# A mixture-of-experts loop with a fixed schedule: one block of 128 slots for each expert, one block shared by every four, and the rest in a loop

## The chip, the cores and the metric

One Trainium2 chip, one of its cores. The metric is device time in microseconds (us) of one launch; every time below is in us unless marked ns. All arithmetic is float32.

## The reference

One layer of a hybrid encoder on 1024 tokens of width 1024: RMSNorm, an input projection, grouped-query attention and a state-space branch, a gated merge, a mixture of experts, a gated per-layer embedding and a last RMSNorm. The change is in the mixture of experts. Its core:

```python
scores = sigmoid(xf @ w_router)                     # 64 experts, 8 chosen for each token
...
def expert_step(acc, ew):
    wg, wu, wd, g = ew                              # 1024x128, 1024x128, 128x1024
    hid = jax.nn.silu(xf @ wg) * (xf @ wu)
    return acc + (hid * g[:, None]) @ wd, None
...
ple_gate = jax.nn.sigmoid(rmsnorm(h, g_ple) @ w_ple_gate)
h = h + ple_gate * (p @ w_ple_proj)
return rmsnorm(h, g_final)
```

The 1024 x 8 = 8192 (token, expert) pairs are unevenly spread: on these inputs 30 of the 64 experts have more than 128 tokens, 7 more than 160, and the largest has 174.

## The kernel before, in words

Five engines run programs of their own and meet at semaphores; each is written out by hand in the order in which it runs (functions under `@block.sync`, `gpsimd`, `scalar`, `vector` and `tensor`). Up to the router all stages are unrolled. There the scores of all tokens are turned, by VectorE, into a table: each chosen pair gets a destination row `DEST`, which is block x 128 + slot. An expert owns as many blocks of 128 slots as it needs (at least one), so the number of blocks is known only at run time; on these inputs it is 94. Two one-hot matrices for each tile of tokens (`blk_one`, L1324, scaled by ScalarE into `blk_hot`, and `slot_hot`, L1328) are multiplied on TensorE (`fill_slots`) into `tab`, which holds for each block (column) and slot (partition) the token's number. `rows` holds each block's expert and its place in the ring of weights, and `ends` each expert's last block and the number of rounds. Meanwhile TensorE computes the shared expert (`shared_gate_up`, `shared_down`).

Then the loop over blocks ("steps"), t = 0, 1, ..., in rounds of two with buffers b = 0 and 1, run by all five engines:

- GpSimd (POOL): `gather(t, b)` copies a column of `tab` to indices (L458) and issues an indirect DMA of the 128 token rows `hn_rows` into `xg` (L462); rows of empty slots are skipped. `store_y(t, b)` (L470) writes the 128 result rows to `y_rows`. Both go through the queue called q0 in the profile.
- SyncE (SP): loads the 64 experts' weights (1.57 MB each: gate and up, interleaved, then down) into the ring `wexp` of four slots (L409). Before each load it waits until the expert that had the slot is done (`y_made`); after each it waits until the load before has landed and tells TensorE so (`w_ready`, L413). Once every four experts it also loads a sixteenth of the gate weight `wpg` (L404). All this is queue q1.
- TensorE (PE): `turn_x(t+1)` transposes the gathered rows (L1816, 8 of 128x128), `turn_h(t-1)` the hidden rows (L1837), `gate_up(t)` multiplies by gate and up (L1828, 8 matmuls of 256 columns), `down(t-1)` by down (L1847, 2 of 512 columns), in that order. Expert and slot are read from `rows` into registers. A float32 matmul shows as two records in the profile, except for transposes.
- ScalarE (ACT, all its operations at L520) copies half of the transposed rows, does silu, and copies half of the result; VectorE (DVE) copies the other halves (L1375, L1394), multiplies (L1381) and copies the transposed hidden rows (L1388). PSUM banks 0 and 1 hold transposed rows, 2 and 3 gate and up of two steps, 4 the hidden rows, 5 and 6 the result.

After the loop every token's eight result rows are gathered and summed with their gates (`gather_pairs`, `sum_pairs`), and the embedding's gate is computed (L1913 to L1915, the weight split in two parts) and multiplied with a projection of `p` (L1901), tile by tile.

Of the kernel before, what the change touches and what calls it, by code (L numbers as in the profile page):

```python
# [16 lines left out]
F32 = mybir.dt.float32  # L17
# [31 lines left out]
MAXB = P  # L49
AHEAD = 3  # L50
SKIP = 4096
RING = 4
# [55 lines left out]
def build(nc, A, out):  # L108
# [29 lines left out]
    with ctx:  # L138
# [105 lines left out]
        ends = sb("ends", [P, E + 2], I32)  # L244
# [4 lines left out]
        wsg = sb("wsg", [P, NC, 2, SH])  # L249
        wsd = sb("wsd", [P, 2, D])  # L250
        h1u = sb("h1u", [P, 2, D])
# [13 lines left out]
        cnt = sb("cnt", [P, 6, E])  # L265

        shT = sb("shT", [P, 2, T])
        shs = sb("shs", [P, 2, HALF])
        h1t = sb("h1t", [P, 2, D])
        h1p = [h1t, h1u]  # L270
        free_to(moe_from)
        wpg = sb("wpg", [P, NC, D])
# [5 lines left out]
        h2t = sb("h2t", [P, 4, D])  # L278
        pg = sb("pg", [P, 2, D])
        pT = sb("pT", [P, 2, T])  # L280
        yhigh = sb("yhigh", [P, D])
# [5 lines left out]
        ylow = nc.alloc_sbuf_tensor_at("ylow", [P, 2 * TOPK - 4, D], F32, offset=at["wexp"])  # L287
        ypair = [ylow[:, n, :] for n in range(2 * TOPK - 4)] + [lp[:, n, :] for n in range(3)] + [yhigh[:]]

        hp_hi, hp_lo = split_over("hp_hi", "xgT", [P, 2, NC, P]), split_over("hp_lo", "xg", [P, 2, NC, P])  # L290
        wpg_hi, wpg_lo = split_over("wpg_hi", "xnT", [P, NC, D]), split_over("wpg_lo", "wpg", [P, NC, D])
# [7 lines left out]
        def _(sp_):  # L299
# [75 lines left out]
            for e in range(RING):  # L375
                dma(wexp[:, e, :], A["w_exp"][e]).then_inc(S(f"ld_w{e}"), 16)
# [21 lines left out]
            for i in range(4):  # L398
                dma(h2t[:, i, :], h2_tiles[i]).then_inc(S(f"ld_e{i}"), 16)
            wpg_parts = wpg[:].rearrange("p c n -> p (c n)").rearrange("p (q n) -> p q n", q=E // RING)  # L400
            dma(wpg_parts[:, 0, :], A["w_ple_gate"][0]).then_inc(S("ld_last"), 16)
# [390 lines left out]
        def _(dve):  # L792
# [591 lines left out]
            def take_h(t, b, early=False):  # L1384
                dve.wait_ge(S("hT_ready"), t + 1)
                if not early:
                    dve.wait_ge(S("y_made"), t)
# [611 lines left out]
```

## Time and profile before

| | |
|---|---|
| median of 3 runs | 1846.26 us (1841.37 to 1848.30) |
| the profiled execution, own time | 1844.5 us |
| its span (first to last instruction) | 1842.7 us |
| TensorE busy / VectorE / ScalarE / GpSimd | 92% / 44% / 23% / 14% of the span |
| mean granted TensorE clock | 0.951 of full speed |
| moved by DMA | 318.39 MB |

The span is one core's, so it is nearly the launch's own time. The busy share is a mean over stages. How long one matmul is shown says how long it was under way, not how far apart two of them are, since they overlap; distances come from the starts. An idle time is put down to what ended it.

### The profile page before, as it was taken

Reading aid. Unit: us, or ns where it says so; the run is one execution under the profiler, and the core shown is the slowest. Engines: PE = TensorE matmul, PEld = TensorE weight load, DVE = VectorE, ACT = ScalarE, POOL = GpSimd, SP = SyncE. Lnnn points to the kernel's source line nnn. Section 1 sums busy time; section 2 is a strip of 40 time slices with the busy share of each in tenths; the row PEclk is TensorE's granted clock in tenths of the full one; section 3 lists DMA queues with packets and bytes.
Section 4 is the critical chain, followed back from the end, with each engine's and each line's share of the span. In section 5 each row is a group of like instructions: output and inputs, shape, how many; then the busy total and the mean of one; then the engine's idle time right before and its main releaser. Section 6 shows DMA issues by size and latency. Waiting matters only on the chain.

```text
span 1842.7 us, 21799 instructions
## 1 busy us (share of the span) xinstructions
PE 1691.7 (92%) x6581; PEld 1132.8 (61%) x6582; DVE 807.7 (44%) x1336; ACT 426.6 (23%) x756; POOL 259.0 (14%) x368
## 2 busy tenths in 40 slices
PE   6998979999999999899897899999899999992997
PEld 5765844444466667545543577777677777761665
DVE  6569495666532121011387222222222222226785
ACT  3111152333331111011111122222122222223434
POOL 0000010000000000000000122222222222225540
PEclk9989588999999999999899999999999999995999
DMA  5692000000030100222421898788978888857881
GB/s 226 254 399 100 0 0 1 1 0 32 0 108 32 63 32 32 91 103 92 171 125 69 330 332 287 271 273 275 352 262 312 324 284 288 312 185 254 287 302 47
DMA packets 75027, 318.39 MB, mean 173 GB/s; under 512 B 14113, under 2 KB 16481, under 8 KB 65377
## 3 DMA queue, kind: packets, MB, share of 16 engines
q1 hardware_dynamic: 30192, 167.74, 26.1%
q0 software_dynamic: 36576, 116.42, 16.9%
q10 hardware_dynamic: 8208, 33.55, 4.6%
q8 instruction: 32, 0.52, 0.1%
q14 instruction: 19, 0.15, 0.0%
HBM read 233.75 MB, written 99.61 MB: 181 GB/s over the span
## 4 chain that ended last, share of the span: by engine, by line
PE 71%; issue 14%; DVE 7%; DMA 5%; POOL 1%; ACT 1%; SPq 0%; POOLq 0%; DVEq 0%; ACTq 0%
PE psum L1828 18%; PE psum L1847 8%; PE psum L1728 6%; PE psum L1653 6%; PE psum L1691 5%; PE psum L1816 4%; PE psum L1705 3%; PE psum L1707 3%; PE psum L1706 3%; PE psum L1765 3%; DVE h2t L1446 3%; PE psum L1639 2%; PE psum L1669 2%; DMA xg<-hn_rows,idx 2%; PE psum L1670 2%
## 5 line engine op out<-in xcount | busy, mean ns | idle before, releaser
L1828 PE MATMUL psum<-wexp,xgT 128*128 x1504 | 353.2, 388 | 16.7 <-DVE xgT L1375 7.0
L1828 PEld LDWEIGHTS psum<-wexp,xgT 128*128 128x128 f32 x1504 | 280.9, 192 | 69.7 <-issue 31.5
L520 ACT ACTIVATE lp<-psum 128x128 f32<-128x128 f32 (+1 forms) x188 | 82.2, 438 | 456.3 <-PE psum L1828 316.3
L1847 PE MATMUL psum<-wexp,lp 128*128 x376 | 176.8, 592 | 1.1 <-DVE lp L1388 1.1
L1381 DVE TENSOR_TENSOR lp<-lp,psum 128x128 f32<-128x128 f32 x94 | 27.1, 288 | 317.8 <-ACT lp L520 317.8
L1653 PE MATMUL psum<-pexp,vaug 128*128 128x512 f32 x256 | 132.1, 597 | 0.0
L1816 PEld LDWEIGHTS psum<-const,xg 128*128 128x128 f32 x752 | 87.6, 141 | 62.0 <-issue 59.8
L1728 PE MATMUL psum<-wout,mergedT 128*128 128x512 f32 x256 | 114.4, 606 | 5.2 <-DMA wout<-in_w_out 5.2
L1394 DVE COPY lp<-psum 128x512 f32<-128x512 f32 x94 | 65.0, 692 | 110.5 <-PE psum L1847 110.5
L520 ACT ACTIVATE pexp<-psum 128x512 f32<-128x512 f32 x128 | 76.4, 597 | 157.5 <-PE psum L1670 157.5
L462 POOL DMA_INDIRECT xg<-hn_rows,idx x96 | 98.8, 1030 | 83.7 <-POOL idx L458 83.7
L797 DVE TENSOR_TENSOR sg<-sg,psum 128x512 f32<-128x512 f32 x32 | 20.6, 684 | 201.5 <-ACT sg L520 201.5
L1816 PE MATMUL psum<-const,xg 128*128 128x128 f32 x752 | 97.9, 273 | 11.7 <-DMA xg<-hn_rows,idx 8.5
L1705 PE MATMUL psum<-xh,wh 128*128 128x512 f32 x256 | 106.0, 414 | 0.0
L470 POOL DMA_DIRECT2D y_rows<-lp x94 | 53.7, 572 | 371.1 <-DVE lp L1394 192.8
L1091 DVE TENSOR_REDUCE smax<-psum 128x1 f32<-128x1024 f32 x64 | 78.0, 1224 | 61.7 <-PE psum L1639 61.7
L1847 PEld LDWEIGHTS psum<-wexp,lp 128*128 128x128 f32 x376 | 71.4, 190 | 51.4 <-issue 46.6
L1707 PE MATMUL psum<-xl,wh 128*128 128x512 f32 x256 | 99.9, 390 | 0.0
L1706 PE MATMUL psum<-xh,wl 128*128 128x512 f32 x256 | 99.7, 389 | 0.0
L449 POOL MEMSET tab<- 128x3 f32 x1 | 0.1, 100 | 643.5 <-ACT xnT L520 643.5
L1728 PEld LDWEIGHTS psum<-wout,mergedT 128*128 128x128 f32 x256 | 49.2, 194 | 65.4 <-issue 65.4
L1669 PE MATMUL psum<-QA,KA 128*128 128x512 f32 x128 | 83.2, 650 | 2.2 <-DMA QB<-smaxT 2.2
(274 smaller groups left out, 2460.3 us busy)
## 6 DMA issues: line engine op xcount, KB each, us to landing
wexp<-in_w_exp SPq DMA_DIRECT2D x64, 1536.0 KB, 8.3
y_rows<-lp POOLq DMA_DIRECT2D x94, 512.0 KB, 7.4
y_rows<-const ACTq DMA_DIRECT2D x1, 32768.0 KB, 89.2
wm<-in_w_merge SPq DMA_DIRECT2D x8, 1408.0 KB, 6.0
htile<-in_x SPq DMA_DIRECT2D x8, 512.0 KB, 3.6
h_rows<-htile SPq DMA_DIRECT2D x8, 512.0 KB, 2.6
hn_rows<-hntile SPq DMA_DIRECT2D x8, 512.0 KB, 2.6
h2t<-h_rows SPq DMA_DIRECT2D x8, 512.0 KB, 10.0
```

Of the source, the lines that this page charges most:

```text
L462: pool_.indirect_dma_start(xg[:, b, :], None, hn_rows, bass.IndirectOffsetOnAxis(idx[:, b:b + 1], 0), bounds_check=T - 1, oob_is_err=False ...
L520: return nc.scalar.activation(out_, in_, func, **kw)
L1653: ins = mm(psum[:, 6 + (2 * h + qh) % 2, :], vaug[:, j, h // REP, at:at + 2 * HD], pexp[:, n % 3, :], start=(j == 0), stop=(j == NT - 1))
L1669: mm(o, KA[:, h // REP, keys], QA[:, h, cols], start=True, stop=False)
L1691: mm(psum[:, 4 * (n % 2) + k, :], wm[f_ % 2][:, at + c, :], src[:, c, cols], start=(c == 0), stop=(c == count - 1))
L1705: mm(o, w_hi, xh[:, c, cols], start=(c == 0), stop=False)
L1706: mm(o, w_lo, xh[:, c, cols], start=False, stop=False)
L1707: ins = mm(o, w_hi, xl[:, c, cols], start=False, stop=(c == NC - 1))
L1728: ins = mm(psum[:, 2 * (i % 2) + nh, :], mergedT[:, c, P * i:P * i + P], wout[:, c, HALF * nh:HALF * nh + HALF], start=(c == 0), stop=(c = ...
L1816: ins = tr(psum[:, c // 4, P * (c % 4):P * (c % 4) + P], xg[:, b, P * c:P * c + P], ident)
L1828: ins = mm(psum[:, 2 + b, 0:2 * F], xgT[:, b, c, :], wexp[:, bass.ds(slot, 1), 2 * F * c:2 * F * c + 2 * F].rearrange("p a n -> p (a n)"), ...
L1847: ins = mm(psum[:, 5 + nh, :], hidT[:, b, :], wexp[:, bass.ds(slot, 1), at:at + HALF].rearrange("p a n -> p (a n)"), start=True, stop=True)
```

## The change

The schedule of the experts becomes fixed. Experts form 16 teams of four. A team has five steps: one block of 128 slots for each expert's first 128 tokens, and one shared block whose four quarters of 32 slots take tokens 129 to 160 of each of the four. These 80 steps (`MAIN`) are unrolled. Tokens from 161 on go to further blocks, which a loop runs in rounds of four (`LOOP`), at least one round; their expert is still read from `rows`. In a shared step every gate, up and down product is four matmuls with 32 columns of the array each, one for each expert's weights.

The ring has eight slots for weights. Its second half lies where the shared expert's weights and rows were (`wsg`, `wsd`, `h1u`, `h1t`, `shT` now share that place), so experts 4 to 7 load after the shared expert. Loads no longer wait for each other: the four slots of a team are freed together, by the `y_made` of its shared step. The gate weight `wpg` gets its place in the ring and loads after step 80. TensorE does two steps' gate and up, then for each of the two: transpose of hidden rows, transpose of gathered rows of two steps on, down. `tab` has 144 columns. The last tile's projection is done before its gate.

```diff
-MAXB = P
-AHEAD = 3
+SIDE = 32
+TEAM = 4
+MAIN = E + E // TEAM
+FULL = SLOTS + SIDE
+MAXB = MAIN + T * TOPK // SLOTS
+AHEAD = 4
...
-RING = 4
+RING = 8
+LOOP = 4
...
-        wsg = sb("wsg", [P, NC, 2, SH])
+        slot_size = (NC * 2 * F + D) * mybir.dt.size(F32)
+        wsg = nc.alloc_sbuf_tensor_at("wsg", [P, NC, 2, SH], F32, offset=at["wexp"] + LOOP * slot_size)
...
             sp_.wait_ge(S("ends_ready"), 1)
-            for e in range(RING - 1):
-                sp_.wait_ge(S(f"ld_w{e}"), 16)
-                sp_.nop().then_inc(S("w_ready"), 1)
+            for e in range(LOOP, RING):
+                dma(wexp[:, e, :], A["w_exp"][e]).then_inc(S(f"ld_w{e}"), 16)
...
-            with sp_.Fori(1, E // RING) as q:
-
-                dma(wpg_parts[:, bass.ds(q, 1), :].rearrange("p a n -> p (a n)"),
-                    A["w_ple_gate"][bass.ds(q, 1)].rearrange("q p n -> p (q n)")).then_inc(S("ld_last"), 16)
-                for r in range(RING):
-                    last = sp_.value_load(ends[0:1, bass.ds(RING * q + (r - RING), 1)], min_val=0, max_val=MAXB)
-                    sp_.wait_ge(S("y_made"), last + 1)
-                    dma(wexp[:, r, :], A["w_exp"][bass.ds(RING * q + r, 1)].rearrange("e p n -> p (e n)"))\
-                        .then_inc(S(f"ld_w{r}"), 16)
-                    k = (r - 1) % RING
-                    sp_.wait_ge(S(f"ld_w{k}"), 16 * q + (16 if r >= 1 else 0))
-                    sp_.nop().then_inc(S("w_ready"), 1)
...
+            for e in range(RING, E):
+                last = (TEAM + 1) * ((e - RING) // TEAM) + TEAM
+                sp_.wait_ge(S("y_made"), last + 1)
+                dma(wexp[:, e % RING, :], A["w_exp"][e]).then_inc(S(f"ld_w{e % RING}"), 16)
...
+            sp_.wait_ge(S("y_made"), MAIN - TEAM - 1)
+            for k in range(LOOP):
+                load_extra(k, k)
+            sp_.wait_ge(S("y_made"), MAIN)
+            for q in range(2 * NC):
+                dma(wpg[:, q // 2, HALF * (q % 2):HALF * (q % 2) + HALF], A["w_ple_gate"][q])                    .then_inc(S("ld_last"), 16)
+            rounds = sp_.value_load(ends[0:1, 0:1], min_val=1, max_val=(MAXB - MAIN) // LOOP)
+            with sp_.Fori(1, rounds) as m:
+                for k in range(LOOP):
+                    sp_.wait_ge(S("y_made"), LOOP * m + (MAIN + k + 1 - LOOP))
+                    load_extra(LOOP * m + k, k)
...
+            sp_.wait_ge(S("moe_done"), 1)
+            dma(h2t[3], h2_tiles[3]).then_inc(S("ld_e3"), 16)
...
+            for t in range(MAIN):
+                pool_.wait_ge(S("xt_ready"), t + 3)
+                gather(t + 4, t % 2)
+                store_y(t, t % 2)
...
-                v.tensor_tensor(blk_one[:], bcast(const[:, C_IOTA:C_IOTA + MAXB], 1, TOPK),
+                v.tensor_tensor(blk_one[:], bcast(iota[:], 1, TOPK),
...
-            def gate_up(t, b, early=False):
-                expert = pe.value_load(rows[0:1, bass.ds(t, 1)], min_val=0, max_val=E - 1)
-                slot = pe.value_load(rows[1:2, bass.ds(t, 1)], min_val=0, max_val=RING - 1)
-                pe.wait_ge(S("w_ready"), expert + 1)
+            def gate_up(t, b, weights, early=False):
+
                 pe.wait_ge(S("xa"), t + 1)
                 pe.wait_ge(S("xd"), t + 1)
                 if not early:
                     pe.wait_ge(S("hid_ready"), t - 1)
+                n = SLOTS // len(weights)
                 for c in range(NC):
-                    ins = mm(psum[:, 2 + b, 0:2 * F], xgT[:, b, c, :],
-                             wexp[:, bass.ds(slot, 1), 2 * F * c:2 * F * c + 2 * F].rearrange("p a n -> p (a n)"),
-                             start=(c == 0), stop=(c == NC - 1))
+                    for q, slot in enumerate(weights):
+                        own_rows = slice(n * q, n * q + n)
+                        ins = mm(psum[own_rows, 2 + b, 0:2 * F], xgT[:, b, c, own_rows],
+                                 wexp[:, slot, 2 * F * c:2 * F * c + 2 * F], start=(c == 0), stop=(c == NC - 1))
...
+            for t in range(0, MAIN, 2):
+                weights = []
                 for k in range(2):
-                    t = 2 * m + (1 + k)
-                    turn_x(t + 1, k, m + 1)
-                    turn_h(t - 1, k)
-                    gate_up(t, (1 + k) % 2)
-                    down(t - 1, k)
...
+                    weights.append(weights_of(t + k))
+                    gate_up(t + k, k, weights[k], t == 0)
+                for k in range(2):
+                    turn_h(t + k, k)
+                    turn_x(t + 2 + k, k, t // 2 + 1)
+                    down(t + k, k, weights[k], t == 0)
...
+                if i == NT - 1:
+                    pe.wait_ge(S("split_lo"), GATE_SPLITS + NC + 2 * i + 2)
+                    project_p(i, 0)
```

Two places where the order of instructions shows it. First SP's queue, the loads of weights. Before, in the loop (one load of four; `ends` is the table of last blocks, `in_w_exp` the weights in memory):

```order
L407 ISA [waits ld_w3]
L407 TENSOR_LOAD ends
L407 ISA x2
L408 REGISTER_ALU
L409 ISA [waits y_made]
L409 DMA wexp<-in_w_exp 128x3072
```

After, from the end of the shared expert on:

```order
L403 DMA wexp<-in_w_exp 128x3072 [waits ends_ready,st_h21,st_h20]
L403 DMA wexp<-in_w_exp 128x3072 x3
L404 DMA gfin<-in_g_final 128x1024
L405 DMA gplec<-in_g_ple 128x8x1
L407 DMA wpp<-in_w_ple_proj 128x2x1024
L408 DMA ptok<-in_p 128x8x256
L410 DMA h2pre<-h_rows 128x1024 x3
L414 DMA wexp<-in_w_exp 128x3072 [waits y_made] x56
```

Between a load and the next one no wait for a landing (`ld_w...`) is left; the waits for `y_made` name the same value for each four.

Second TensorE around a shared step (L1837 transposes gathered rows, L1856 hidden rows, L1850 is gate and up, L1868 down). Before, in a step of the loop, from the transposes to the first of eight matmuls of gate and up:

```order
L1816 MATMUL psum<-const,xg 128x128 x7
L1834 REGISTER_ALU
L1837 MATMUL psum<-const,lp 128x128 [waits hT_taken,hid_ready]
L1820 ISA
L1820 TENSOR_LOAD rows
L1820 ISA x2
L1821 ISA
L1821 TENSOR_LOAD rows
L1821 ISA x2
L1822 REGISTER_ALU
L1828 ISA [waits xd,hid_ready,xa,w_ready]
L1828 MATMUL psum<-wexp,xgT 128x256
```

After, steps 4 (shared) and 5:

```order
L1850 MATMUL psum<-wexp,xgT 32x256 [waits xd,hid_ready,xa,ld_w3]
L1850 MATMUL psum<-wexp,xgT 32x256 x31
L1850 MATMUL psum<-wexp,xgT 128x256 [waits xd,hid_ready,xa,ld_w4]
L1850 MATMUL psum<-wexp,xgT 128x256 x7
L1856 MATMUL psum<-const,lp 128x128 [waits hid_ready]
L1837 MATMUL psum<-const,xg 128x128 [waits xd,xa,gathered0]
L1837 MATMUL psum<-const,xg 128x128 x7
L1868 MATMUL psum<-wexp,lp 32x512 [waits yd,ya,hT_taken]
L1868 MATMUL psum<-wexp,lp 32x512 x7
L1856 MATMUL psum<-const,lp 128x128 [waits hid_ready]
L1837 MATMUL psum<-const,xg 128x128 [waits xd,xa,gathered1]
L1837 MATMUL psum<-const,xg 128x128 x7
```

The wait for gathered rows (`gathered0`) still stands two steps behind the transposes that free the buffer; register work is gone.

## Rows read from the trace of the kernel before

**Rows 1.** Windows: the loop's steady part, engines' busy time, clock, DMA
```profile
core 0: us, PE busy (x) PEld busy (x) DVE busy (x) ACT busy (x) POOL busy (x), PEclk, DMA share, GB/s
1045.00:1660.00 615.00, 591.53 (x2665) 440.68 (x2664) 172.03 (x369) 135.46 (x277) 165.26 (x275) 0.99 0.83 292
```

**Rows 2.** By line, L1816 and L1847: ns min/median/max, first and last start us
```profile
L1816 PE MATMUL psum<-const,xg x752: 272/273/421, 1027.8 to 1644.0; 128*128 128x128 f32 x188
L1847 PE MATMUL psum<-wexp,lp x376: 592/592/692, 1042.2 to 1658.7; 128*128 x188
```

**Rows 3.** The chain of waits late in the loop: start us, us, what
```profile
1616.02 1.72 PE psum L1847 x4
...
1618.72 3.61 PE psum L1828 x16
...
1648.00 1.72 PE psum L1847 x4
```

**Rows 4.** Waits of TensorE in 1045 to 1660: total us, times, longest
```profile
PE psum L1828 <- DVE xgT L1375: 7.0, 8, 1.4
PE psum L1816 <- DMA xg<-hn_rows,idx: 6.7, 3, 3.8
PE psum L1828 <- issue: 4.9, 13, 0.9
```

**Rows 5.** DMA queues from 1044 to 1060: packets, MB, share of 16 engines
```profile
DMA packets 1452, 6.71 MB, mean 419 GB/s; under 512 B 205, under 2 KB 205, under 8 KB 1192
q1 hardware_dynamic: 905, 4.87, 74.0%
q0 software_dynamic: 546, 1.84, 28.5%
```

**Rows 6.** DMA issues from 1027 to 1660: count, KB each, median us to landing
```profile
wexp<-in_w_exp SPq DMA_DIRECT2D x60, 1536.0 KB, 8.2
xg<-hn_rows,idx POOLq DMA_INDIRECT x94, 6.7
```

**Rows 7.** The chain of waits from 1044 to 1064
```profile
1047.12 12.99 DMA xg<-hn_rows,idx
```

**Rows 8.** Timeline of TensorE from 1054 to 1069: start us, us, what, idle before
```profile
1054.63 1.88 PE L1847 MATMUL psum<-wexp,lp 128*128 x4
1060.33 1.29 PE L1816 MATMUL psum<-const,xg 128*128 128x128 f32 x8 [3.82 <-DMA xg<-hn_rows,idx]
...
1062.54 6.33 PE L1828 MATMUL psum<-wexp,xgT 128*128 x16 [0.71 <-DVE xgT L1375]
1068.71 1.88 PE L1847 MATMUL psum<-wexp,lp 128*128 x4
```

**Rows 9.** Windows behind that wait, columns as in rows 1
```profile
1060.00:1065.00 5.00, 3.96 (x15) 3.15 (x16) 0.89 (x2) 0.60 (x1) 1.21 (x2) 0.60 1.00 417
```

**Rows 10.** Timeline of TensorE in the state-space stage, narrow matmuls and full ones
```profile
102.59 1.15 PE L1558 MATMUL psum<-const,vp 128*128 128x128 f32 x8 [0.20 <-ACT wsu L520]
105.85 3.71 PE L1571 MATMUL psum<-Ug,wsu 128*64 128x128 f32 x64 [0.78 <-ACT wsu L520]
```

**Rows 11.** Timelines of POOL and TensorE: a gather, and the transposes that need it
```profile
1302.80 1.03 POOL L462 DMA_INDIRECT xg<-hn_rows,idx  x1 [0.87 <-POOL idx L458]
1312.89 0.27 PE L1816 MATMUL psum<-const,xg 128*128 128x128 f32 x1
```

**Rows 12.** Timeline of VectorE in the routing
```profile
935.83 0.69 DVE L1258 SCALAR_TENSOR_TENSOR rt<-cnt,psum 128x512 f32<-128x512 f32 x1
978.20 0.69 DVE L1270 TENSOR_TENSOR shT<-shs,psum 128x512 f32<-128x512 f32 x1 [6.32 <-ACT shs L520]
1006.26 1.22 DVE L1324 TENSOR_TENSOR blk_one<-const,dst 128x1024 f32<-128x1024 f32 x1
```

**Rows 13.** Timelines of TensorE and ScalarE at the end
```profile
1829.57 3.59 PE L1901 MATMUL psum<-wpp,pT 128*128 128x512 f32 x8
1829.77 1.11 ACT L520 ACTIVATE pg<-psum,stat 128x1024 f32<-128x1024 f32 x1 [3.13 <-PE psum L1915]
```

More of the change, by code:

```diff
@@ L766, in square_of @@
                 own.wait()
-                own.add(f(junk, h2t[:, i % 4, :], ACT.Square, accum_out=stat[:, 0, i:i + 1]))
+                own.add(f(junk, h2t[i % 4], ACT.Square, accum_out=stat[:, 0, i:i + 1]))
                 own.wait()
@@ L1239, in _ @@
                                                in1=rt[:, SEL, i, :], op0=ALU.add, op1=ALU.mult))
+            numbers = const[:, C_IOTA:C_IOTA + P]
+            TEAM_NO, AT_MAIN, TO_SIDE, TO_EXTRA = range(4)
+            own.add(v.tensor_copy(iota[:, 0:P], numbers))
+            tsc(iota[:, P:MAXB], numbers[:, 0:MAXB - P], float(P), ALU.add)
+            tsc(place[:, TEAM_NO], numbers[:, 0:E], 1.0 / TEAM, ALU.mult, -(TEAM - 1) / (2 * TEAM), ALU.add)
+            own.wait()
+            tsc(place[:, TEAM_NO], place[:, TEAM_NO], ROUND, ALU.add)
@@ new lines, in _ @@
+            own.wait()
+            tsc(place[:, TEAM_NO], place[:, TEAM_NO], ROUND, ALU.subtract)
+            own.wait()
+            tt(place[:, AT_MAIN], place[:, TEAM_NO], numbers[:, 0:E], ALU.add)
+            own.add(v.scalar_tensor_tensor(out=place[:, TO_SIDE], in0=place[:, TEAM_NO], scalar=float(TEAM),
+                                           in1=numbers[:, 0:E], op0=ALU.mult, op1=ALU.subtract))
+            own.add(v.scalar_tensor_tensor(out=place[:, TO_EXTRA], in0=place[:, TEAM_NO],
+                                           scalar=float(SLOTS * TEAM // SIDE), in1=numbers[:, 0:E],
+                                           op0=ALU.mult, op1=ALU.add))
@@ L1244, in _ @@
             pos = psum[:, 3, :].rearrange("p (i e) -> p i e", i=NT)
+            tt(r_(DEST), pos, bcast(place[:, AT_MAIN], 1, NT), ALU.add)
+            own.add(v.scalar_tensor_tensor(out=r_(MASKED), in0=pos, scalar=float(SLOTS),
+                                           in1=bcast(place[:, TO_SIDE], 1, NT), op0=ALU.is_ge, op1=ALU.mult))
+            own.wait()
+            tsc(cnt[:, 2, :], cnt[:, 2, :], 1.0 / SLOTS, ALU.mult, off, ALU.add)
+            tt(r_(DEST), r_(DEST), r_(MASKED), ALU.add)
@@ L1361, in _ @@
             dve.wait_ge(S("rows_ready"), 1)
-            own.add(v.tensor_copy(rows[0:2, 0:MAXB], psum[0:2, 3, 0:MAXB]))
+            own.add(v.tensor_copy(rows[0:2, 0:P], psum[0:2, 3, 0:P]))
             own.wait()
@@ new lines, in _ @@
+            pe.wait_ge(S("ends_ready"), 1)
+            rounds = pe.value_load(ends[0:1, 0:1], min_val=1, max_val=(MAXB - MAIN) // LOOP)
+            with pe.Fori(0, rounds) as m:
+                for n in range(0, LOOP, 2):
+                    t = LOOP * m + (MAIN + n)
+                    for k in range(2):
+                        pe.wait_ge(S(f"ld_w{n + k}"), 16 * m + 16 * (E // RING + 1))
+                        gate_up(t + k, k, [n + k])
+                    for k in range(2):
+                        turn_h(t + k, k)
+                        turn_x(t + 2 + k, k, LOOP // 2 * m + (MAIN + n + 2) // 2)
+                        down(t + k, k, [n + k])
@@ L1879, in _ @@
+            steps = pe.snap(LOOP * rounds + MAIN)
+            pe.wait_ge(S("xa"), steps + 2)
+            pe.wait_ge(S("xd"), steps + 2)
+            pe.wait_ge(S("ld_last"), 16 * (2 * NC + 4))
             for k in range(4):
@@ L1884, in _, with project_p @@
             pe.wait_ge(S("pT_taken"), 4)
+            def project_p(i, b):
+                for nh in range(2):
+                    for c in range(2):
+                        ins = mm(psum[:, b + nh, :], pT[:, c, P * i:P * i + P],
+                                 wpp[:, c, HALF * nh:HALF * nh + HALF], start=(c == 0), stop=(c == 1))
+                ins.then_inc(S("prj_ready"), 1)
             for i in range(NT + 1):
```

280 lines of the change are left out of this document (126 added, 154 removed).

## The prediction

> **What bounds the kernel now.** I read the windows first. The mixture of experts (steps of 128 token slots, one expert each) runs from 1027.8 to 1659.3 us [rows 2], a third of the program. In its steady part TensorE is busy 591.5 of 615.0 us at a granted clock of 0.99, while the 16 DMA engines are busy 0.83 of the time at 292 GB/s [rows 1]. So TensorE bounds it, and DMA is not far behind. The view by line gives the number of steps: L1847 has 376 matmul records, four per step, so 94 [rows 2]; the chain gives their price: from 1616.02 to 1648.00 five steps pass without a gap, 6.40 us each (1.72 of it "down", 3.61 gate-and-up, the rest transposes) [rows 3]. 94 x 6.40 = 601.6 of 631.5 us; 29.9 us are start and gaps.
>
> The waits show what the gaps are: few, and mostly the copy of the transposed rows ahead of L1828 (7.0 us) and the gather (6.7 us, of which one of 3.8) [rows 4]. That single wait tells most for this change. From 1044 to 1060 the SP queue held several transfers at once. The DMA engines ran full at 419 GB/s. In these 16 us the SP queue (q1) moved 4.87 MB, 304 GB/s, and the POOL queue (q0: gathers and stores) 1.84 MB, 115 GB/s [rows 5]. A gather issued at 1047.12 took 12.99 us instead of the median 6.7 [rows 6, 7]. TensorE sat 3.82 us, and its granted clock fell to 0.60 (it had sat idle before): the next gate-and-up took 6.33 us instead of 3.7 [rows 8, 9]. From one "down" to the next (1054.63 to 1068.71) that step lasted 14.08 us, 7.7 over its 6.40.
>
> **The change, part by part.**
>
> *Fewer steps, for sure.* Counting the reference's routing on these inputs: 30 experts have over 128 tokens and 7 over 160 (at most 174). Before: one block per started 128, 94. After: 80 fixed steps, and 7 blocks of rest, rounded to two rounds of four: 88 steps. 88 x 6.40 = 563.2 us, a gain of 38.4.
>
> *Sixteen shared steps.* Each issues 64 + 16 matmul records on 32 columns of the array in place of 16 + 4 on 128, every one streaming as long as before. The trace before has one such place: L1571 writes alternating halves of 64 columns, and 64 records take 3.71 us, 58 ns each, though 128 columns stream in each; L1558, on all 128 columns, takes 8 in 1.15 us, 144 ns [rows 10]. So pieces of the array do work at once, and 58 ns is a price for a load and a matmul together. 64 x 58 ns = 3.7 us, what gate-and-up costs today; the 16 of "down" are bounded by streaming, 1.7 us if four run at once. I take 0.5 us per shared step for the changes between widths: +8 us. Bounds: 0 below, and above no overlap at all (a record then streams as long as now, 3.72 us / 16 = 0.23 and 1.72 / 4 = 0.43), (64 x 0.23 - 3.7) + (16 x 0.43 - 1.7) = 16.2 us a step, 259 us. I choose near the low end, since the L1571 row is the same kind of matmul with different streams.
> The page TensorE: Matmul & The Clock Gate of the Trainium skill (Part 3, on packing) reports 2.38 times for three pieces of 32 columns, 79% of ideal; as an estimate that gives (3.7 + 1.7) x 0.26 = 1.4 us a step, +23 in place of +8, and the sum would be 15 us higher. The trace has no 32-wide group to decide between them.
>
> *Step order in pairs.* PE does both gate-and-ups, then transposes and downs, so the x copies have another group of matmuls ahead of their reader: I take the 7.0 us of L1828 as gone. POOL's gather keeps its room: issued at 1302.80 it is needed at 1312.89, 10.1 us [rows 11], and in the new order again two steps on, less two or three small waits. Register loads ahead of each group go too (4.9 us of "issue" at L1828 [rows 4]), not counted. So the 29.9 us of start and gaps become 29.9 - 7.7 (the one event, priced below) - 7.0 = 15.
>
> *Expert loads in fours.* This is the term that decides. Before, SP issued a load (1.57 MB, 8.2 us to land [rows 6]) when one expert was done, and waited for the load before it: rarely two in the queue. Now four are issued back to back when a team's shared step is done. Weights themselves are not late: a burst is 6.29 MB, at 304 GB/s 20.7 us, and is wanted 32 us later. What is late is behind it: a step's store and gather (0.52 + 0.38 MB) at 115 GB/s need 7.9 us where TensorE wants 6.40. In 20.7 us 2.6 steps are served, not 3.2: 0.6 steps, 3.9 us, and the gather takes about 13 us against 10.1 us of room. The buffers' slack takes some of this, a fall of the clock (2.6 us, 6.33 against 3.7) gives some back. I take 4 us a burst. Bounds: 0 (slack absorbs it, as at most other long gathers) and 7.7 (the event above). There are 16: the start (experts 4 to 7 with 4.2 MB of small loads behind them, 10.5 MB in one go), fourteen in the ring, one of extras. 16 x 4 = 64 us, bounds 0 and 123. The late gate weight (4.2 MB) stands ahead of the last four extra loads on SP, wanted four steps (25.6 us) later; 5.8 MB at 304 GB/s is 19 us, so nothing is added.
> The page DMA: Bandwidth & Descriptors of the Trainium skill (Queues, rings and completion order) says that an engine takes turns between queues by whole packets of many descriptors. As an estimate: a load holds every engine 1.57 MB / 419 GB/s = 3.75 us between any two transfers of POOL, a burst lasts some 19 us and lets two steps through where three are due, 6.4 us each, 102 in place of 64.
>
> *Outside the loop.* Routing: five 0.69 us passes in place of one and some small ones; some 3 us; but VectorE later waits 6.32 us for the shared expert, so hidden. Then one-hots are 144 wide for 128: 1.22 us becomes 1.37 [rows 12], some 1 us over the last tiles, where VectorE is the bound. At the end the last projection moves ahead of the last gate: before, its 3.59 us covered the sigmoid of 1.11 [rows 13], which now stands bare: +1.2. If the pair gathers, the split of the gate weight and the sums stay as they are, they add nothing; h2t's fourth tile, loaded late, is due several tiles on.
>
> **Sum.** 563.2 + 8 + 15 + 64 = 650 against 631.5, +19; with +1.0 and +1.2, +21. The profiled execution took 1844.5 us (span 1842.7), and the median of the runs is 1846.3, 1.8 more: **1867 us**.
>
> **Rivals.**
> A, *faster: bursts cost nothing.* Slack absorbs the long gathers. For it: TensorE waited for a gather three times in 615 us [rows 4]; all the stage's traffic (68 loads, 88 stores, 8192 gathered rows and 8 MB besides, some 195 MB) needs 465 us at 419 GB/s. Against it: [rows 5 to 9]. The sum without the 64 is 1803; with 2 us a burst 1835. The same page of the skill (Rules for kernel authors: issue a DMA early and wait for it late) speaks for this side, where the ring's depth only helps. Chance 0.30.
> B, *no difference,* 2 to 3.3 us a burst, 1835 to 1856: 0.12.
> C, *the forecast's own case,* 3.3 to 7.7 us a burst: 1856 to 1926, 0.43.
> D, *pieces of the array overlap two at a time or not at all.* Two: (64 x 0.116 - 3.7) + (16 x 0.215 - 1.7) = 5.4 us a shared step, +87 in place of +8; the slower steps give the gathers time, say 20 us for the bursts: 1902. Not at all: 1844.5 + 1.8 + 2.2 + 563 + 259 + 15 - 631.5 = 2054. For it: [rows 10] show two halves, never four quarters. Chance 0.15 (two thirds for the first).
> The change not doing what it says (a ninth extra block, a third round of four): it needs nine or more blocks of rest where there are seven; next to nothing.
>
> **Numbers.** About 0.5% (9 us) is what a measurement can tell from no change. Faster 0.30, same 0.12, slower 0.58. The range leaves out a tenth on each side: 1800 (case A with nothing for the bursts) to 1935 (the bursts at their upper bound, or 32-wide pieces at a poor overlap); the likeliest case alone has 1856 to 1926.
>
> **What will show it.** Matmul records of the down line: 72 x 4 + 16 x 16 = 544. A shared gate-and-up of some 4 us; 15 us would be D. Median landing of weights near 14 us rather than 8.2, of gathers in a burst near 13, and TensorE waiting for them right behind each shared step, in a rhythm of five steps, with the granted clock falling there: a team of five at 36 us, not 32.5. If the waits for gathers come to under 15 us, the forecast is wrong and A right; if the granted clock stays at 0.99 the fall isn't paid.

## The result, and the profile after

The changed kernel took 1856.2 us, median of 7 runs (1851.59 to 1861.1), beside 1846.26 for the kernel before on the same chip: ratio 1.0059, 95% interval 1.0039 to 1.0079. That is 0.6% slower, 9.9 us. The forecast was 1867 us, 21 us slower, with slower the likeliest. The sign came out and the total lies within the range, but the change is about half of the one forecast, and several terms of the sum missed in opposite directions. The terms are what this part is about.

The profiled execution has a span of 1849.9 us. First the engines' busy time and the chain that ended last, from the page of the changed kernel:

```profile
PE 1663.7 (90%) x7383; PEld 1087.7 (59%) x7383; DVE 803.1 (43%) x1325; ACT 419.5 (23%) x740; POOL 247.3 (13%) x354
...
DMA xg<-hn_rows,idx 16%; PE psum L1850 8%; PE psum L1751 6%; PE psum L1676 6%; PE psum L1714 5%; PE psum L1868 4%; PE psum L1730 3%; PE psum L1728 3%; PE psum L1729 3%; PE psum L1837 3%; PE psum L1662 2%; PE psum L1692 2%; PE psum L1693 2%; DVE h2pre L1468 2%; PE psum L1788 2%
```

The gather of token rows is now the largest entry of the chain. The view by line gives TensorE's three main groups in the loop (busy us, mean ns | idle us before them), and the waits of TensorE from 1026 to 1666 us confirm it:

```profile
L1850 PE MATMUL psum<-wexp,xgT 128*128 128x256 f32 (+1 forms) x2176 | 315.5, 381 | 0.0
L1868 PE MATMUL psum<-wexp,lp 128*128 128x512 f32 (+1 forms) x544 | 175.3, 614 | 0.0
...
L1837 PE MATMUL psum<-const,xg 128*128 128x128 f32 x720 | 101.0, 286 | 65.0 <-DMA xg<-hn_rows,idx 62.5 <-DVE h1u L1362 1.6 <-DVE xgT L1399 0.9
```
```profile
PE psum L1837 <- DMA xg<-hn_rows,idx: 62.5, 26, 6.6
```

544 records of "down" are the 72 x 4 + 16 x 16 foretold. L1850 and L1868 wait for nothing any more; before, L1828 had several kinds of wait [rows 4]. All idle time in the steps is in one place: the transposes (L1837) wait for gathered rows, 26 times, 62.5 us. The window that answers to [rows 1], same columns:

```profile
1045.00:1660.00 615.00, 556.66 (x3450) 390.62 (x3449) 159.83 (x343) 125.22 (x257) 152.44 (x256) 0.97 0.79 305
```

TensorE is less busy (556.7 for 591.5 us), DMA engines too (0.79 for 0.83), and the granted clock is lower. Neither is saturated: the loop waits for the time that one gather takes. The DMA queues and issues from 1070 to 1500 us (packets, MB, share of 16 engines; then count, KB, median us to landing):

```profile
q1 hardware_dynamic: 6912, 75.50, 43.1%
q0 software_dynamic: 17191, 56.53, 36.5%
...
wexp<-in_w_exp SPq DMA_DIRECT2D x48, 1536.0 KB, 15.2
y_rows<-lp POOLq DMA_DIRECT2D x60, 512.0 KB, 9.0
xg<-hn_rows,idx POOLq DMA_INDIRECT x60, 10.1
```

Against [rows 6] a load takes 15.2 us to land for 8.2, a gather 10.1 for 6.7. How a wait looks in TensorE's timeline (start us, us, what, idle before):

```profile
1375.67 1.97 PE L1837 MATMUL psum<-const,xg 128*128 128x128 f32 x8 [5.92 <-DMA xg<-hn_rows,idx]
1377.43 3.58 PE L1868 MATMUL psum<-wexp,lp 128*128 128x512 f32 x4
1380.85 7.21 PE L1850 MATMUL psum<-wexp,xgT 128*128 128x256 f32 x80
...
1388.15 1.04 PE L1837 MATMUL psum<-const,xg 128*128 128x128 f32 x8
```

After 5.92 us of idling, the transposes take 1.97 us and "down" 3.58; undisturbed they take 1.04 and 1.88. In the window 1376 to 1381 us TensorE is busy without a break and the granted clock is 0.52, near its lower level of 1.2 GHz for 2.4; from 1388 to 1390 it is 1.00 again. Of the 26 waits, 24 (58.3 of the 62.5 us) are at the second transposes of a pair, so for the gather issued second. The six waits over 4 us come 72 to 75 us apart from 1156 on, once in two teams (an odd number of steps in a team against pairs of steps), with short ones between.

The shared steps, in the timeline of the same engine:

```profile
1047.35 7.07 PE L1850 MATMUL psum<-wexp,xgT 128*128 128x256 f32 x32
...
1057.94 1.88 PE L1868 MATMUL psum<-wexp,lp 128*128 128x512 f32 x4
1059.76 7.31 PE L1850 MATMUL psum<-wexp,xgT 128*32 128x256 f32 x80
...
1067.98 1.92 PE L1868 MATMUL psum<-wexp,lp 128*32 128x512 f32 x16
...
1072.59 7.07 PE L1850 MATMUL psum<-wexp,xgT 128*128 128x256 f32 x32
```

The row of 7.07 us is the gate-and-up of two ordinary steps, that of 7.31 one ordinary and one shared step (16 + 64 records; the view names one shape of the merged row). By these durations a shared step costs 0.24 us more there and 0.04 in "down". But matmuls overlap, and what a step costs is read from the starts: from one pair's gate-and-up to the next it is 12.41 us (1047.35 to 1059.76) for two ordinary steps and 12.83 (1059.76 to 1072.59) for an ordinary and a shared one. So a shared step costs 0.42 us more here, the changes between widths included. And an ordinary step takes 6.2 us, less than the 6.40 of the forecast.

From the first transpose to the last "down" the loop takes 637.6 us (1026.1 to 1663.7), before 630.9 [rows 2]: +6.7. The part after it takes 186.2 us for 184.0; the rest of the difference of the spans is 1.7 the other way, ahead of the loop.

### The profile page after: what moved, and what is told of

Its sections match the earlier page's. It is cut to its first block, busy times and chain, and to the rows that moved or that the text cites. A ratio compares the mean times of both kernels' runs of the same rounds, so it can differ in the third digit from the quotient of the medians.

```text
span 1849.9 us, 19350 instructions
## 1 busy us (share of the span) xinstructions
PE 1663.7 (90%) x7383; PEld 1087.7 (59%) x7383; DVE 803.1 (43%) x1325; ACT 419.5 (23%) x740; POOL 247.3 (13%) x354
## 4 chain that ended last, share of the span: by engine, by line
PE 55%; DMA 18%; issue 15%; DVE 9%; POOL 2%; ACT 1%; POOLq 0%; SPq 0%; DVEq 0%
DMA xg<-hn_rows,idx 16%; PE psum L1850 8%; PE psum L1751 6%; PE psum L1676 6%; PE psum L1714 5%; PE psum L1868 4%; PE psum L1730 3%; PE psum L1728 3%; PE psum L1729 3%; PE psum L1837 3%; PE psum L1662 2%; PE psum L1692 2%; PE psum L1693 2%; DVE h2pre L1468 2%; PE psum L1788 2%
## 5 line engine op out<-in xcount | busy, mean ns | idle before, releaser
L1850 PE MATMUL psum<-wexp,xgT 128*128 128x256 f32 (+1 forms) x2176 | 315.5, 381 | 0.0
L1850 PEld LDWEIGHTS psum<-wexp,xgT 128*128 128x128 f32 (+1 forms) x2176 | 250.4, 153 | 80.3 <-issue 33.8
L1868 PE MATMUL psum<-wexp,lp 128*128 128x512 f32 (+1 forms) x544 | 175.3, 614 | 0.0
L531 ACT ACTIVATE lp<-psum 128x512 f32<-128x512 f32 (+1 forms) x176 | 76.7, 437 | 388.2 <-PE psum L1850 248.0
L1837 PE MATMUL psum<-const,xg 128*128 128x128 f32 x720 | 101.0, 286 | 65.0 <-DMA xg<-hn_rows,idx 62.5
L1837 PEld LDWEIGHTS psum<-const,xg 128*128 128x128 f32 x720 | 85.0, 148 | 86.3 <-DMA xg<-hn_rows,idx 71.5
L531 ACT ACTIVATE pexp<-psum 128x512 f32<-128x512 f32 x128 | 76.4, 597 | 157.5 <-PE psum L1693 157.5
L1412 DVE COPY lp<-psum 128x128 f32<-128x128 f32 x88 | 25.7, 292 | 186.0 <-PE psum L1856 186.0
L478 POOL DMA_INDIRECT xg<-hn_rows,idx x92 | 94.5, 1027 | 79.2 <-POOL idx L474 75.1
L1399 DVE COPY xgT<-psum 128x512 f32<-128x512 f32 x90 | 62.3, 692 | 88.8 <-PE psum L1837 88.8
L1418 DVE COPY lp<-psum 128x512 f32<-128x512 f32 x88 | 60.4, 687 | 82.5 <-DMA y_rows<-lp 45.9
L1868 PEld LDWEIGHTS psum<-wexp,lp 128*128 128x128 f32 (+1 forms) x544 | 59.3, 159 | 50.1 <-issue 50.1
## 6 DMA issues: line engine op xcount, KB each, us to landing
wexp<-in_w_exp SPq DMA_DIRECT2D x72, 1536.0 KB, 14.2
```

Source lines behind the costliest of these rows:

```text
L478: pool_.indirect_dma_start(xg[:, b, :], None, hn_rows, bass.IndirectOffsetOnAxis(idx[:, b:b + 1], 0), bounds_check=T - 1, oob_is_err=False ...
L531: return nc.scalar.activation(out_, in_, func, **kw)
L1837: ins = tr(psum[:, c // 4, P * (c % 4):P * (c % 4) + P], xg[:, b, P * c:P * c + P], ident)
L1850: ins = mm(psum[own_rows, 2 + b, 0:2 * F], xgT[:, b, c, own_rows], wexp[:, slot, 2 * F * c:2 * F * c + 2 * F], start=(c == 0), stop=(c == ...
L1868: ins = mm(psum[own_rows, 4 + 2 * b + nh, :], hidT[:, b, own_rows], wexp[:, slot, at:at + HALF], start=True, stop=True)
```

## Experiments

Eleven kernels were run. Unless said otherwise each is the changed kernel with one edit. The kernel before took 1844.6, 1841.5 and 1841.9 us in the three groups of runs. The changed kernel's 1856.2 us were taken beside 1846.3, so differences to it hold to some 5 us; the ratios do not have this fault. "Loop" is the time from the first transpose to the last "down", in the profiled execution.

**Loads one a step.**

```diff
 for e in range(RING, E):
     last = (TEAM + 1) * ((e - RING) // TEAM) + TEAM
-    sp_.wait_ge(S("y_made"), last + 1)
+    sp_.wait_ge(S("y_made"), last + 1 + e % TEAM)
```

> Load k of a burst (k = 0 to 3) waits for k more steps, so that the four loads of a team are asked for one a step instead of all at once; nothing else is changed, and each still has some 32 us before its weights are wanted. Theory (the burst is what holds the gathers up): TensorE's waits for gathers fall from 62.5 us to below 10, the stage from 638 us to 570 to 580, the kernel from 1856 to 1785 to 1800. Rival (the 66.5 GB/s more or less of q0 are short whatever the order of the loads, or the waits come from POOL's queue): waits stay over 40 us, the kernel 1835 to 1860. Third (spread loads come too late): waits for weights at L1850, over 1860.

1833.2 us, ratio 0.9934 (0.9909 to 0.9959); loop 619.0 us. Waits of TensorE:

```profile
PE psum L1837 <- DMA xg<-hn_rows,idx: 45.3, 24, 3.7
```

The loads now land in 9.5 us, nearly as before the change, and the long waits are gone (at most 3.7 us). But most of the waiting stays, in 24 places, and the gathers' median is 10.6 us. The theory fell, and the rival came nearer, if 2 us off its range: the burst explains 18.6 us of the loop, not the whole. Something else in the changed kernel makes gathers late.

**Loads in three parts of 4 KB a partition.**

```diff
-    dma(wexp[:, e % RING, :], A["w_exp"][e]).then_inc(S(f"ld_w{e % RING}"), 16)
+    for n in range(3):
+        cols = slice(D * n, D * n + D)
+        dma(wexp[:, e % RING, cols], A["w_exp"][e][:, cols]).then_inc(S(f"ld_w{e % RING}"), 16)
```
(the loads of the last rounds likewise; TensorE waits for 48 counts a load)

> Each load of 12 KB a partition becomes three of 4 KB a partition, in bursts as before (a gathered row is 4 KB too). If the DMA engines take turns between the queues packet by packet, the gathers' share grows with the shorter packets of the loads: a gather in a burst takes 4 to 6 us instead of 8.5, waits 10 to 35 us, the kernel 1800 to 1830. If what they share does not hang on the length of a row (or packets are cut to one size anyway), nothing changes: waits 55 to 70 us, 1850 to 1862. If twelve issues instead of four matter on SP: no sign, since SP waits 450 us a stage.

1782.8 us, ratio 0.9665 (0.9624 to 0.9706): 73 us less than the changed kernel, the bursts being still there. The direction is the theory's, the size is not: it is below the 1800 to 1830 expected, though the gathers, at a median of 7.5 us, are slower than the 4 to 6 expected. Loop 566.8 us. Waits, and the queues from 1070 to 1500 us:

```profile
PE psum L1842 <- DMA xg<-hn_rows,idx: 8.6, 8, 3.8
```
```profile
q1 hardware_dynamic: 23500, 85.60, 51.4%
q0 software_dynamic: 19265, 63.30, 39.5%
```

Here the rows of the queues can be read closely. Share x 16 engines x 430 us / packets is the time of one packet on its engine. In the changed kernel q1: 0.431 x 6880 / 6912 = 0.429 us for 10.9 KB; q0: 0.365 x 6880 / 17191 = 0.146 us. With three parts q1: 0.150 us for 3.6 KB, q0 0.141. A gather of 128 rows, spread evenly, is 8 on each of the 16 engines. If it takes turns with a load row by row, 8 x (0.146 + 0.429) = 4.6 us against long rows and 8 x (0.141 + 0.150) = 2.3 against short ones, and in a queue of gather, store and gather the third lands after 13.8 or 7.0 us. These are rough estimates: the medians measured are 10.1 and 7.5, in the same order but closer together, and the same working gives 5.2 for the six parts below, where 7.1 was measured. It shows how longer rows could make a gather wait, and not that the engines do take turns row by row.

**Four buffers for gathered rows.**

```diff
-    pool_.wait_ge(S("xt_ready"), t + 3); gather(t + 4, t % 2)
+    pool_.wait_ge(S("xt_ready"), t + 3); gather(t + 6, (t + 2) % 4)
```
(and `xg` has four tiles; written short)

> Four buffers for gathered rows instead of two, gather t+6 is asked for where gather t+4 was: each has 12.8 us more before TensorE wants it; the bursts stay. Theory (a gather in a burst is 4 to 6 us late on a slack of some 10 us): all waits for gathers vanish, the clock stays at full speed, 1785 to 1800. Rival (the whole of q0 falls behind for the length of a burst, some 20 us, gathers and stores alike): part of the waits stays, at the gathers or as waits of ACT and DVE for stores that pass to TensorE: 1810 to 1840.

1792.6 us, ratio 0.9712 (0.9671 to 0.9753); loop 576.9 us. Gathers are as slow as ever (median 11.3 us), and nobody waits for them. What was late next shows in the waits of TensorE and of VectorE:

```profile
PE psum L1862 <- DVE lp L1411: 19.1, 8, 3.6
```
```profile
DVE lp L1424 <- DMA y_rows<-lp: 134.6, 37, 9.5
```

The copy of the result (L1424) waits for a store on the same queue q0 to free its buffer, and behind it on VectorE stands the multiplication (L1411) that TensorE wants. So both readings held in part: no wait for gathers, and 19.1 us handed on from late stores.

**No load traffic.**

```diff
-    dma(wexp[:, e % RING, :], A["w_exp"][e]).then_inc(...)
+    dma(wexp[:, e % RING, 0:4], A["w_exp"][e][:, 0:4]).then_inc(...)
```

> The 56 loads of experts 8 to 63 bring 4 of 3072 columns (so these blocks are computed with the weights of earlier experts); all instructions and waits stay. It gives the price of the load traffic of this stage: theory 73 us of 638, stage 563 to 572, kernel 1778 to 1790. Rival (gathers late on their own account, or shared steps dear): over 1810.

The kernel leaves out 3068 of the 3072 columns of the 56 loads, so these experts are computed with other weights; the instructions and waits stay. 1783.7 us, ratio 0.9669 (0.9629 to 0.9708), as the theory said; loop 570.2 us, waits 11.8 us, gathers 4.9 us. The waits that are left are at the loop's two ends, where the loads are still whole: from 1070 to 1500 us TensorE is busy for 430.00 of 430. TensorE's three groups are busy 578.2 us here and 591.8 in the changed kernel (315.5 + 175.3 + 101.0): 13.6 us more, which fits the lowered clock after waits and comes on top of them. And the kernel is no faster than with all loads in short rows. So nearly all of the traffic's price goes with the row length, and next to none with the bytes.

**Both gathers of a pair ahead of its stores.**

```diff
-for t in range(MAIN): wait xt_ready t+3; gather(t + 4, t % 2); store_y(t, t % 2)
+for t in range(0, MAIN, 2):
+    for k in range(2): wait xt_ready t+k+3; gather(t + k + 4, k)
+    for k in range(2): store_y(t + k, k)
```
(written short)

> POOL asks for both gathers of a pair before it asks for the pair's two stores; in the changed kernel the first block's store stands ahead of the second gather. Bursts and 12 KB rows of the loads stay. Theory (the waits that stayed with spread loads are at the second turn of a pair, whose gather lies behind a gather and a store on q0, 1.5 MB in 4 us): gathers 8 to 9 us instead of 10.1, waits 25 to 45 us instead of 62.5, kernel 1820 to 1842. Rival (q0 as a whole is slow while the loads are in flight, the order on it does not matter): waits 55 to 70, kernel 1850 to 1860; stores late would show as waits of ACT and DVE for y_rows.

1823.5 us, ratio 0.9887 (0.9839 to 0.9936); loop 609.3 us. The order on q0 does matter: waits for gathers are 29.4 us, though their median hardly moved (9.8 us). The waits also moved: 5.7 us are left at the second transposes of a pair, where 58.3 were, and 23.7 stand at the first, where 4.2 were. POOL's timeline in the changed kernel shows what stood ahead of a second gather there:

```profile
1097.75 1.03 POOL L478 DMA_INDIRECT xg<-hn_rows,idx  x1 [0.85 <-POOL idx L474]
1100.00 0.57 POOL L486 DMA_DIRECT2D y_rows<-lp  x1 [1.22 <-DVE lp L1418]
1100.57 0.20 POOL L474 CAST idx<-tab 128x1 int32<-128x1 f32 x1
1101.62 1.03 POOL L478 DMA_INDIRECT xg<-hn_rows,idx  x1 [0.85 <-POOL idx L474]
1102.65 0.57 POOL L486 DMA_DIRECT2D y_rows<-lp  x1
1109.36 0.18 POOL L474 CAST idx<-tab 128x1 int32<-128x1 f32 x1 [6.14 <-PE psum L1837]
```

Two gathers and two stores go out within some 6 us, then 6 us nothing. This gather left POOL at 1102.65, TensorE was ready for it at 1111.12 (8.5 us of room) and got it at 1113.07, 10.4 us after its issue. The kernel before issued one gather and one store a step, evenly. Part of the gain was handed back as waits for stores (8.2 us of TensorE for VectorE).

**Four parts by partitions.** Each load as four transfers of 32 partitions, rows of 12 KB as in the changed kernel.

> Each load is split in four by partitions (32 rows of 12 KB each), where three loads by columns (128 rows of 4 KB) took 73 us off. Same bytes, more issues, the same length of row. Theory (the queues take turns by packet, and it is the packet's length that counts): no gain, waits 50 to 75 us, kernel 1845 to 1870. Rival (more and smaller transfers in themselves let the gathers through): as with the three parts, waits under 20 us, 1780 to 1800.

2027.9 us, ratio 1.1005 (1.0952 to 1.1058), far worse than either side said. The window 1070 to 1500 us:

```profile
1070.00:1500.00 430.00, 320.96 (x1880) 219.34 (x1873) 86.51 (x184) 67.68 (x138) 81.96 (x138) 0.87 0.89 237
```

The DMA engines are busy 0.89 of the time and move 237 GB/s, where the changed kernel moves 308. A packet of q1 lasts longer than in the changed kernel, 0.521 us for 0.429, and carries less, 8.2 KB for 10.9 (53.8% of 16 engines, 7100 packets, 58.27 MB). Why transfers to 32 partitions are served worse is not shown. So this run mixes two effects and does not decide between packets and transfers. The one with the short rows in memory below was made for that.

**The kernel before, loads in three parts** (the same edit in its `Fori` and for the first four experts).

> The kernel before with its loads in three parts of 4 KB a partition, as control. Its waits for gathers are 6.7 us and its loads come one a step. Theory: gathers 4.5 to 6 us instead of 6.7, a gain of 3 to 10 us (1835 to 1843), from those waits and the clock; so the 73 us are not a gain that any kernel gets from shorter rows. Rival (long rows cost the kernel before as much, hidden in its gaps of 0.3 us a step): 1800 to 1830.

1821.4 us, ratio 0.9882 (0.9833 to 0.9931); loop 606.6 us for 630.9. A gain of 20 us, and 24.3 in the loop: the rival was right, the theory wrong. Waits of TensorE in its loop:

```profile
PE psum L1832 <- issue: 1.8, 4, 0.9
PE psum L1820 <- DMA xg<-hn_rows,idx: 1.3, 1, 1.3
...
PE psum L1832 <- DVE xgT L1379: 0.9, 1, 0.9
```

Before, these were 5.5, 8.5 and 7.0 us over the whole loop ([rows 4] for its steady part). Nothing but the loads is cut here, so nearly all of those waits, also the ones filed under VectorE's copy and under "issue", were the doing of the loads' long rows. That the late gather passes its delay to the copies, and the wait is put down to whoever ended it last, is a reading: it is seen in [rows 8], where 3.82 us for a gather are followed by 0.71 for a copy, and not shown for the others. The gathers' median did not fall (6.9 for 6.7 us); the longest did, from 12.9 to 8.2 (1070 to 1590 us).

**Six parts of 2 KB.** As three parts, with columns of `HALF`.

> The changed kernel with loads in six parts of 2 KB a partition. If turns are by packet, the loads now move half as many bytes a turn as the gathers' 4 KB rows: gathers 5 to 7 us, waits under 6 us, kernel 1775 to 1785, and loads land later (over 14 us). Rival (short rows cost the DMA engines in themselves): waits for weights or gathers come up again, over 1790.

1777.0 us, ratio 0.9650 (0.9601 to 0.9698), as the theory said; loop 561.2 us, waits 4.9, and one window shows TensorE at 428.97 of 430 us:

```profile
1070.00:1500.00 430.00, 428.97 (x2776) 304.06 (x2769) 127.30 (x275) 100.84 (x206) 122.82 (x205) 1.00 0.95 353
```

Gathers' median 7.1 us. A packet of q1 lasts 0.079 us. Short rows are served a little worse (1.8 KB / 0.079 us x 16 = 369 GB/s, where the long ones had 407), and it does no harm here.

With nearly no waits left the price of a step can be read from starts of gate-and-up. First the kernel before with three parts (one step apart), then this one (a pair apart):

```profile
1312.98 3.72 PE L1832 MATMUL psum<-wexp,xgT 128*128 x16
1319.32 3.72 PE L1832 MATMUL psum<-wexp,xgT 128*128 x16
```
```profile
1312.39 7.31 PE L1855 MATMUL psum<-wexp,xgT 128*32 128x256 f32 x80
1325.23 7.07 PE L1855 MATMUL psum<-wexp,xgT 128*128 128x256 f32 x32
1337.54 7.21 PE L1855 MATMUL psum<-wexp,xgT 128*128 128x256 f32 x80
```

An ordinary step takes 6.34 us before (also the median of all 93 distances) and 12.31 / 2 in the changed order (6.19 on average over its undisturbed pairs). Ten steps, two of them shared, take 62.79 us in most places, so a shared step costs (62.79 - 10 x 6.19) / 2 = 0.45 us more than an ordinary one.

**Short rows in memory, one transfer.** The weights of an expert lie as three pieces of 128 rows of 4 KB.

```diff
-    dma(wexp[:, e % RING, :], A["w_exp"][e])
+    dma(wexp[:, e % RING, :].rearrange("p (a n) -> p a n", n=D), A["w_exp"][e].rearrange("a p n -> p a n"))
```

> The weights lie in memory in three pieces of 128 rows of 4 KB, and each expert is still one transfer of 1536 KB, asked for in bursts as in the changed kernel. Same bytes, same number of issues, only the row is shorter. Theory (the length of a row decides how the queues share the engines): as the three transfers by columns, waits for gathers under 15 us, kernel 1778 to 1795. Rival (it was the number of transfers that let the gathers through, and the split by partitions failed because 32 partitions are served badly): waits 50 to 70 us, kernel 1848 to 1862.

1784.8 us, ratio 0.9661 (0.9606 to 0.9716). As many transfers as in the changed kernel, as many bytes; only the row differs:

```profile
PE psum L1841 <- DMA xg<-hn_rows,idx: 15.6, 13, 3.4
```
```profile
q1 hardware_dynamic: 21436, 84.18, 50.7%
...
wexp<-in_w_exp SPq DMA_DIRECT2D x56, 1536.0 KB, 18.4
```

With 71 us off, the length of the row is shown as the cause, and the number of transfers excluded as the main one. The waits for gathers are at the edge of what was expected (under 15). The profiled execution is the longest of four (1790.95 us of 1783.5 to 1791.0), so a small extra by the split into transfers can't be told.

**Six parts, one a step, last projection as before.** Three edits: six parts; load k of a burst k steps later; `project_p` of the last tile after its gate.

> The version meant to beat both: six parts of 2 KB a partition, load k of a burst k steps later, and the last projection after the last gates again (as in the kernel before). Against 1777.0 us with six parts alone: waits for gathers 0 to 3 us instead of 4.9, the end 1.1 us shorter (the last sigmoid runs under the projection); 1769 to 1776. Rival (spread loads take the engines from the gathers at every step, as they did with long rows, where 45 us of waits stayed): 1777 to 1785.

1778.7 us, ratio 0.9630 (0.9588 to 0.9671), beside 0.9650 for six parts alone in another group: no difference that can be told. The expected 1769 to 1776 was missed, and the time lies in the rival's range. But the rival's reason is not seen: waits for gathers are 5.1 us for 4.9, and the loop takes 562.0 us for 561.2. With short rows the burst costs nothing that can be told, so there is nothing to spread. The part behind the loop takes 185.4 us for 186.1: 0.7 of the 1.1 us foretold for the sigmoid, within what such a difference scatters (184.0 to 187.0 over the runs). Both versions beat both kernels.

**One a step and gathers first, long rows.**

> With the long rows: loads one a step and both gathers of a pair ahead of its stores. Spreading alone gave 1833.2 (waits 45.3), the order alone 1823.5 (waits 29.4). If burst and order are two causes that add up, waits fall under 15 us and the kernel takes 1795 to 1812. Rival (both only shift which transfer is late; the long rows are the one cause): waits 20 to 40 us, 1815 to 1830.

1815.2 us, ratio 0.9826 (0.9769 to 0.9883), so a gain, though one of 2% is not sure; loop 598.9 us, waits 32.4 us (24 times). In the loop the two edits take 18.6 and 28.3 us off one by one, 38.7 together. They help, and 32 us above the 566.8 of the short rows remain. The rival was right: with rows of 12 KB in q1, some transfer of q0 was late in every order that was tried.

## Why the forecast was right in sum and wrong in its terms

The loop can be split by terms. Six parts stand for the changed kernel without the cost of long rows; us, steps priced by their starts:

| term | forecast | measured |
|---|---|---|
| 88 steps | 563.2 (6.40 each) | 544.7 (6.19 each) |
| shared steps, extra | 8 | 7.2 (0.45 each) |
| start and gaps | 15 | 9.3 (561.2 less the two above) |
| bursts of loads | 64 | 76.4 (637.6 - 561.2, all that long rows cost) |
| sum | 650 | 637.6 |

The first three terms were 25 us too many together and the last 12 too few. That the total came within 11 us is in part luck.

*The price of a step, 6.40 us: the step that failed.* The number of steps was right, 88 for 94, and at 6.34 us each the six fewer are worth 38.0. But I priced the new steps by the old ones. With both gate-and-ups first and no register loads ahead of them a step takes 6.19 us, some 13 us less over 88 steps; I had named the register loads and not counted them. The order and the register loads came together in the change, and no run separates them. Another 5 us come from reading 6.40 off five steps late in the loop, where the median is 6.34 with short rows. With rows of 4 KB on both sides the loop goes from 606.6 to 566.8 us, 39.8 less, and the kernel from ratio 0.9882 to 0.9665, 2.2%: 38.0 for the fewer steps and 13 for the cheaper ones, less 7.2 for the shared ones and some 4 more of gaps.

*Shared steps, forecast +8 (0 to 259): measured +7.2.* The 0.5 us a step that I took for the changes between widths were a guess, and measured are 0.45, so that the hit has luck in it. Rival D is out. A shared gate-and-up is 7.31 - 7.07/2 = 3.78 us for 64 records; as an estimate, one after another at an ordinary step's pace (3.54 us for 16, 0.22 each) they would take 14.2. Four pieces of 32 columns run 3.75 times faster than in turn, 94% of ideal. The page TensorE: Matmul & The Clock Gate of the Trainium skill (Part 3) reports 2.38 times for three pieces, 79% of ideal. As an estimate that made +23 in place of +8. The trace, with four pieces, measures more overlap than that, and it decides.

*Start and gaps, forecast 15: measured 9.3 with six parts, 14.9 with three.* The size is near, the reason was wrong. I read the 7.0 us of L1828 as the order's and hoped the pairs would save it; I left the other 15 us as given. The kernel before with shorter rows shows 24.3 of the 29.9 us to be the doing of the loads' long rows.

*"POOL's gather keeps its room": right, and it missed the point.* The room did nearly stay (9.5 us for 10.1 in the case shown, from the start of the issue). But the pair order issues two gathers and two stores in a bunch, and the second gather stands behind a gather and a store of its own queue, some 0.9 MB. I had watched when a gather is issued, not what is ahead of it on q0.

*Bursts, forecast 64 (0 to 123): right in kind, wrong in place, a little small.* Waits of 62.5 us and 13.6 of slower matmuls make 76, and taking the long rows away gives 70.8 in the loop (three parts) or 76.4 (six). The mechanism of [rows 5 to 9] is real: gathers late behind loads, and a lower granted clock after the long waits (0.52 beside 1.00). But four loads at a time are only 18.6 us of it; the pair order on POOL is at least as much (28.3), and the two together leave 32 that only shorter rows remove. "The term that decides" was traffic, with the burst as its smaller part. Net of the 24.3 us that the kernel before already paid, the change saved 39.8 us and brought 46.5 of new cost of long rows: 6.7 us longer.

*The page's rule.* DMA: Bandwidth & Descriptors of the Trainium skill (Queues, rings and completion order) says that an engine takes turns between queues at whole packets of several descriptors. I had turned that, as an estimate, into a load as one whole turn, 102 us; measured are 71 to 76. The run with one transfer of short rows shows that a transfer of the same 1.57 MB lets the gathers through, so not every load of that size can be one turn. Whether a load of long rows is one, with a third as many rows, no run here shows, and so the way in which a long row holds up the other queue stays open. Shown is that its length does.

*Outside the loop.* Forecast +1.0 ahead of the loop and +1.2 behind it; the loop starts 1.7 us earlier, and the part behind it is 2.2 us longer. The last sigmoid stands bare, as foretold, between the last gate and VectorE (ScalarE's timeline):

```profile
1839.22 1.11 ACT L531 ACTIVATE late<-psum,stat 128x1024 f32<-128x1024 f32 x1 [6.62 <-PE psum L1951]
```

The single microseconds of these parts scatter as much as the terms, so they are plausible and not shown.

Of the signs named ahead, these held: 544 records, weights landing near 14 us (14.2 over the whole kernel), a team of five at 36 us (637.6 / 17.6 = 36.2), shared gate-and-up near 4 us. The rhythm was not of five steps but of ten for the long waits. Rival A fell in the changed kernel, and would be the true one with short rows: 1777 to 1785 us, below the 1803 it was priced at, because the steps are cheaper too and the gaps smaller.

## What to carry to other kernels

Where a bulk load and small urgent transfers share the DMA engines, look at the bytes in one contiguous row of each before moving anything in time: a partition row of 12 KB beside rows of 4 KB cost the changed kernel's loop 71 us and that of the kernel before 24, and cutting a load into column parts of 2 to 4 KB took three lines. When steps are grouped in pairs, look at what each queue then receives in a bunch, since the room between issue and use says nothing of what stands ahead in the queue. A wait put down to an engine's copy or to "issue" may be a late transfer one hop on; take the transfer's cause away in the kernel before, as a control, before counting such gaps as another part's gain. When steps are reordered or register work is taken out, price a step anew, from starts and not from durations.

## What the runs showed that was not expected

- More DMA traffic in less time with shorter packets: 308 GB/s at a share of 0.80 with rows of 12 KB, 347 with 4 KB and 353 at 0.95 with 2 KB (1070 to 1500 us), though a single short row is served some 10% less efficiently. The gain comes from TensorE no longer stopping.
- Splitting by partitions is not splitting by columns: four transfers to 32 partitions each brought the engines to 237 GB/s at 0.89 busy, and the kernel to 1.10 of the time.
- Four 32-column pieces of float32 matmuls cost some 0.45 us more a step than one of 128 columns, though they are four times as many records.
- A wait for gathers of 5.92 us cost about 2.6 us more afterwards: 1.97 - 1.04 and 3.58 - 1.88 us, at a granted clock of 0.52.
